# Prompt attention from the fifth query tile: how many transpose-and-value steps stand behind each unit of scores

**Trace summary.** One profiled execution on the slowest core, in us unless ns is written; L12 is line 12 of the kernel. 1 busy time (PEld: TensorE's weight loads), 2 busy tenths in 40 slices (PEclk: granted clock), 3 DMA queues, 4 the chain that ended last, 5 costly groups with the idle time before them and its releaser, 6 DMA issues.

```text
span 2624.2 us, 44708 instructions
## 1 busy us (share of the span) xinstructions
PE 2534.1 (97%) x18212; PEld 2106.2 (80%) x18212; DVE 913.6 (35%) x2523; ACT 640.1 (24%) x1639; POOL 492.0 (19%) x485
## 2 busy tenths in 40 slices
PE   9999988989999889999999999999999999999997
PEld 4555565446666644599999999999999999999996
DVE  2223143227766433425223222223323232323222
ACT  1212132226766423311111111111111111111110
POOL 0000032010000202412222311322313131313121
PEclk9999988989999989999999999999999999999998
DMA  5000076022000453597777887888989999999896
GB/s 209 13 24 22 15 176 125 0 94 98 1 1 1 145 146 113 181 333 243 270 237 259 276 296 275 267 311 278 307 314 301 331 312 332 310 324 317 310 326 246
DMA packets 282076, 534.07 MB, mean 204 GB/s; under 512 B 52463, under 2 KB 94295, under 8 KB 281660
## 3 DMA queue, kind: packets, MB, share of 16 engines
q1 hardware_dynamic: 231244, 470.69, 50.6%
q0 software_dynamic: 33648, 47.92, 8.3%
q10 hardware_dynamic: 16976, 12.56, 1.8%
HBM read 492.75 MB, written 43.48 MB: 204 GB/s over the span
## 4 chain that ended last, share of the span: by engine, by line
PE 61%; DMA 1%; DVE 0%; POOL 0%; issue 0%; SPq 0%; ACT 0%; POOLq 0%; ACTq 0%; DVEq 0%
PE eo L2348 37%; PE eo L2374 19%; PE eo L2199 4%; DMA cache_rows<-summed_rows 0%; DMA out_xp<-w_up 0%; DMA slot_tokens_gates<-token_gate_s,dest_s 0%; PE etp L2223 0%; POOL summed_rows L2136 0%; PE erp L2245 0%; DMA summed_rows<-window_rows,row_index_cur 0%; SPq L2109 0%; POOL x_rows L2130 0%; DMA x_rows<-h_rows,row_index_cur 0%; ACT hT_e L2402 0%; PE erp L2237 0%
## 5 line engine op out<-in xcount | busy, mean ns | idle before, releaser
L2348 PE MATMUL eo<-rg_oret,cache_rows 128*128 128x128 f32 (+19 forms) x4096 | 505.3, 286 | 0.5 <-DVE rg_oret L2654 0.5
L2348 PE MATMUL eo<-rg_oret,w_up 128*128 128x128 f32 (+19 forms) x4096 | 505.2, 286 | 0.0
L2348 PEld LDWEIGHTS eo<-rg_oret,cache_rows 128*128 128x128 f32 x4096 | 502.1, 191 | 1.3 <-DVE rg_oret L2654 1.3
L2348 PEld LDWEIGHTS eo<-rg_oret,w_up 128*128 128x128 f32 x4096 | 502.1, 191 | 0.0
L2374 PE MATMUL eo<-rg_oret,mixT 128*128 128x128 f32 (+19 forms) x3968 | 493.2, 286 | 0.0
L2374 PEld LDWEIGHTS eo<-rg_oret,mixT 128*128 128x128 f32 x3968 | 489.2, 191 | 1.1
L2673 DVE TENSOR_SCALAR window_rows<-eo,b_up_cur 128x128 f32<-128x128 f32 (+19 forms) x256 | 93.7, 366 | 993.3 <-PE eo L2348 993.3
L2136 POOL DMA_INDIRECT summed_rows<-window_rows,row_index_cur x149 | 235.3, 1579 | 1053.6 <-ACT window_rows L2454 1017.6
L364 PE MATMUL zp<-w_in,xnT 128*128 128x512 f32 (+3 forms) x816 | 303.3, 528 | 1.6 <-DVE xnT L598 1.0
L2465 ACT ACTIVATE window_rows<-window_rows 128x128 f32<-128x128 f32 (+19 forms) x256 | 82.4, 322 | 850.6 <-DVE window_rows L2673 850.6
L364 PEld LDWEIGHTS zp<-w_in,xnT 128*128 128x128 f32 x816 | 148.9, 193 | 134.3 <-issue 115.0
(11 more groups left out here) (493 smaller groups left out, 2113.3 us busy)
## 6 DMA issues: line engine op xcount, KB each, us to landing
cache_rows<-in_w_up SPq DMA_DIRECT2D x64, 2048.0 KB, 15.3
w_up<-in_w_up SPq DMA_DIRECT2D x64, 2048.0 KB, 12.5
mixT<-in_w_down SPq DMA_DIRECT2D x64, 2048.0 KB, 12.3
w_in<-in_w_in SPq DMA_DIRECT2D x3, 2048.0 KB, 12.1
x<-in_x_prompt SPq DMA_DIRECT2D x8, 512.0 KB, 3.9
w_up<-in_x_prompt SPq DMA_DIRECT2D x8, 512.0 KB, 3.5
summed_rows<-window_rows SPq DMA_DIRECT2D x8, 512.0 KB, 2.7
h_rows<-h SPq DMA_DIRECT2D x8, 512.0 KB, 3.6
```

Source lines behind the costliest of these rows:

```text
L2348: mm = nc.tensor.matmul(up[c % 2][:, h, :N], U[c // 4][:, h, kk, w0:w0 + P], hT[:, kk, :N], start=(kk == 0), stop=(kk == KC - 1))
```

**Starting point.**

| | us |
|---|---|
| time, median of 3 runs (lowest, highest) | 2625.35 (2620.64, 2625.82) |
| the profiled execution's own time | 2625.98 |
| its span in the trace | 2624.2 |
| TensorE matmul busy in the span | 2534.1 (97%) |
| VectorE busy | 913.6 (35%) |
| ScalarE busy | 640.1 (24%) |
| last four tiles and the drain, 687 to 880 us: TensorE busy | 177.14 of 193 |
| of it the drain behind the last scores, 862 to 880 us | 15.32 of 18 |

**Computes.**

```python
Q_BLK = 128; NSA_HEADS = 8; NSA_GROUPS = 2; WINDOW = 512; N_MEM = 256
# for each tile of 128 queries: three branches, and the memory
sc = einsum('bqghd,bngd->bghqn', q, kc) * scale          # compressed keys (63)
pc = softmax(where(mc, sc, NEG));  oc = einsum('bghqn,bngd->bqghd', pc, vc)
...
ss = einsum('bqghd,bgqsd->bghqs', q, ksel) * scale        # causal keys, up to 1024
psel = softmax(where(ms, ss, NEG)); osel = einsum('bghqs,bgqsd->bqghd', psel, vsel)
...
mw = (dpos >= 0) & (dpos < WINDOW)                        # window keys, up to 640 per tile
pw = softmax(where(mw, sw, NEG));   ow = einsum('bghqs,bsgd->bqghd', pw, vw)
o = gates[..., 0:1] * oc + gates[..., 1:2] * osel + gates[..., 2:3] * ow
...
s = einsum('bqhd,bmhd->bhqm', mq, mkv[:, :, 0]) * HEAD_DIM ** -0.5    # memory, 256 keys
p = softmax(s); o_mem = einsum('bhqm,bmhd->bqhd', p, mkv[:, :, 1])
```

**Change tried.**

`DUE` is the number of steps that a unit from the fifth tile on has room for. For L it goes from 3 to as many steps as an L unit of its tile has (3, 3, 4, 4 for tiles 4 to 7), for M from 2 to 3. W keeps 3 and C keeps 2. The steps themselves and their order are the same; only behind which unit they stand is changed.

```diff
-    DUE = {"L": 3, "W": 3, "M": 2, "C": 2}
+    DUE = {"L": lambda qt: -(-(qt + 1) // 2), "W": lambda qt: 3, "M": lambda qt: 3, "C": lambda qt: 2}
...
-        room = DUE[UNITS[x][0]] if x < len(UNITS) and UNITS[x][1] >= 4 else len(pending)
+        room = DUE[UNITS[x][0]](UNITS[x][1]) if x < len(UNITS) and UNITS[x][1] >= 4 else len(pending)
```

**After the run.** About level: a run takes 0.21% more time than it did.

| | before | after |
|---|---|---|
| time, median (lowest, highest), us | 2622.23 (2617.24, 2629.23) | 2627.70 (2622.42, 2633.20) |
| span of the profiled execution, us | 2624.2 | 2625.7 |

The ratio is 1.0021, with a 95% interval of 1.0012 to 1.0029: about 5.5 us slower (3.1 to 7.6). Timed again later, in the last experiment, the same kernel gave 1.0009 (1.0000 to 1.0018).

What follows compares the result with a forecast made beforehand. TensorE was taken to set the pace in the last four tiles, except where scores behind wide units wait for exponentials. Terms +4.8 + 0.5 - 2.2 gave +3.1 us: 2628.5 us, range 2622 to 2633.5 us.

Steps and rivals of the forecast that it cites:

- The loss behind L: Five L units of tiles 6 and 7: fourth turn held by the second step's eviction, about 0.95 us each, 4.8 us.
- The end's part of it: At the end, with nothing pending, the last W unit's scaling is no longer hidden: 0.5 us lost.
- The gain behind M: Third step behind M fills about 1.0 us of a 1.5 us wait; 2.2 us gained in the sum.
- the fifth and sixth tile: Tiles 4 and 5: step taken from the following L, whose wait grows by nearly as much; about 0.2 us gained.
- The last two tiles: Tiles 6 and 7: the time filled by the third step behind M is won, about 2 us.
- The count at the end: Steps left behind the last scores, by the lists: 11 before the change, 4 after; the work is the same.
- The sum: Whole kernel: +4.8 + 0.5 - 2.2 = +3.1 us, or 2628.5 us.
- From the stretch to the whole: Everything behind the prompt attention follows in order, so what is won or lost there reaches the end one to one.
- Within 0.2%: Whole kernel's time within 0.2% of before: chance 0.67, against 0.08 for faster and 0.25 for slower.
- The strongest rival: Behind L: fourth turn not held by that eviction, step fills 0.2 to 0.7 us waits; 2621 us, no separate chance given.

Runs made afterwards that it cites:

- the last experiment: The changed kernel, unedited, timed beside its version with the third transpose of four-step units done four times, on one chip: 1.0009 against 1.0001 of the kernel before.

**Why the prediction was nearly right, and where its terms were off.**

**The main cause.** The change is slower because TensorE and ScalarE wait on each other in a bad order. A step is the transposes of at most two key tiles on TensorE, their copy out of PSUM on ScalarE (the eviction) and, two steps later, the matmuls by the values. Behind an L unit (scores of the long, causal keys) that has four steps, the fourth step's transposes need the buffer that ScalarE frees with the second step's eviction, and ScalarE does that eviction only behind both groups of the unit's exponentials. There are five such units, and in each TensorE sat idle for 1.5 to 2.0 us. With that one eviction moved ahead of the exponentials, and all steps left where the change puts them, the kernel went from 1.0021 to 0.9973 of the time before (each against the kernel before timed beside it), and the stretch from the fifth tile to the end of the prompt attention from 201.5 us (at full clock) to 194.3 us.

**The loss behind L: right.** The prediction named this wait and put it at 0.95 us lost in each of five units, 4.8 us, and 0.5 us more at the end, where nothing is pending to hide the last scaling. With only the third step behind M (the memory unit) the stretch took 196.38 us, with the fourth steps behind L added 201.48 us at full clock: 5.1 us, against 5.3 us forecast. The end's part of it was smaller than the 0.5 us: the waits behind the last scores are 0.6 us, against 0.2 us with the step behind M alone and 0.4 us in the kernel before, so the five units account for about 4.7 us. The prediction had the scores behind the last L unit start 2.0 us later than before; counted from the start of that unit's own scores they start 1.8 us later in the profile at full clock (7.76 against 5.92 us), and 2.1 us later (8.05 us) in the one where the clock fell ahead of them. The Trainium skill, page "Perfetto Trace Analysis", section "Tensor Engine Instruction (MATMUL, LD_WEIGHTS)", says that ScalarE's queue is strictly first in, first out; the trace agrees, as behind the last L unit the eviction starts at 865.45 us, right when the second exponentials end, though its transposes had been done since 862.8.

**The gain behind M: right way, too small.** The scores that follow M wait for ScalarE, and the third step fills part of that wait. The prediction took 2.2 us for it: 1.0 us in each of the last two tiles and 0.2 us for the two before. Alone, the third step behind M shortened the stretch by 3.4 us. The wait behind M fell by 4.2 us in sum (6.0 to 1.8), 1.05 us for each of four, and the waits behind L took back only 1.0 us. The term that was too small is that of the fifth and sixth tile, where the prediction said that the step is taken from the following L unit, whose own wait grows by nearly as much. In the sixth tile that is so: the wait behind M fell by 0.9 us and those behind L grew by 0.7 us, with a new wait of 0.2 us for VectorE's scaling of the compressed-key unit. In the fifth no L unit loses a step: the wait behind M fell from 1.6 to 0.6 us and the one behind L stayed at 0.4 us, so 1.0 us was gained there. The last two tiles gave about the 2.0 us that were forecast (waits of 8.9 us before, 6.8 us with the step), and the end 0.2 us more.

**The count at the end: off by one.** The prediction counted 11 steps behind the last scores; there were 12. That changed nothing in the sum, as the work is the same wherever it stands.

**The sum.** With the gain at its measured size, the order of the queues costs 5.1 - 3.4 = 1.7 us (201.48 against 199.76 us), less than the 3.1 us forecast. The time was 5.5 us (3.1 to 7.6) longer at first and 2.4 us (0 to 4.7) when it was timed again. So the forecast difference lies in both intervals (at the lower edge of the first), and partly by luck: the gain that it had too small and the clock that it left out pull opposite ways, by 1.2 and 1.6 us.

**From the stretch to the whole.** The prediction took it that what is won or lost in this stretch reaches the end one to one. In the profiles it doesn't quite: the same code behind it, from the last copy of attention output to a copy some 9 us later, took 9.41 us in the kernel before, and 8.28, 8.28 and 9.42 us in three profiles of the changed one, with the granted clock at 0.50 for about 7 us there in the kernel before and in the third of the changed one, and for about 3.4 us in the other two. Counted up to that later copy, the changed kernel at full clock is 0.6 us behind and not 1.7 us. Whether the arrangement causes it is open, as the kernel before has one profile.

**What was left out: the clock.** The prediction priced all of TensorE's work at full clock. In three profiles of the changed kernel the granted clock fell from 1.00 to 0.50 in two, none and one of the five places behind the new idle times, and the stretch took 204.70, 201.48 and 203.05 us. Its mean, 203.1 us, is 3.3 us above before. One such place makes the next unit's 38 matmuls take 6.28 instead of 4.67 us. The Trainium skill, page "TensorE: Matmul & The Clock Gate", section "What's actually happening", says that the clock is gated by how busy the array has been, with 1.2 and 2.4 GHz as its two levels; the profiles agree, as the granted clock is 0.50 inside these places (826.5 to 829 us, for example) and 1.00 outside them. When the idle time was filled with repeated transposes, the clock stayed at 1.00 in all three profiles of this stretch. But the filled kernel measured 0.9998 and 1.0001 against 1.0021 and 1.0009 unfilled, and the arrangement with the L part alone gained nothing from filling (1.0039 against 1.0036). So the clock's part of 1.6 us in the mean is seen in the profiles and is not settled in the time.

**The chances.** "Within 0.2%" got the most, 0.67, and the ratio came out at 1.0021, just over that bound; at 1.0009 the second time. The sum stood at 0.12%, and the term that could raise it, a slower clock behind each new idle stretch, wasn't weighed. The strongest rival, that the fourth turn isn't held by the eviction, is what happens once the eviction stands ahead: then the kernel is faster, by 7 us (4 to 9).

**What to carry to other kernels.**

When more work is put behind a stage to fill a wait, follow the buffer that the added piece needs through the other engine's queue: with two transpose banks, the fourth piece needs the second eviction, and that must stand ahead of the long instructions in that queue. A change of two numbers can hold a gain and a loss of like size; measured apart they were -3.4 and +5.1 us, and with the eviction moved both parts gained together (-5.5 us). An idle time on a busy TensorE can cost more than its own length, since the clock may fall behind it: 1.6 us more in the place measured.

**What was not expected of the hardware.**

Idle times of only 1.4 to 2.0 us, in work that was otherwise dense, were followed by half the clock in 5 of 23 cases over four profiles (three of the changed kernel, one of the kernel with the L part alone). Each time the lower clock lasted about 3 us, for example 834 to 837 us at 0.50. Which of the places it hits differs from one execution to the next for the same program, and one profile of the changed kernel had none. The four profiles together had no such fall ahead of the first of these waits within the stretch, and neither the kernel before nor the one with the M part alone had one in the stretch. All five followed one of the 13 waits of 1.7 to 2.0 us, which all stand in the last tile; none followed one of the ten of 1.4 to 1.6 us, which all stand in the tile ahead of it. Length and place change together here, so these profiles can't tell which of them matters. Right behind the stretch TensorE waits 3.5 us for VectorE, and there the clock was at 0.50 for some 3 to 7 us in each of the ten profiles.
